# Which engine sums the last two expert rows of each step, and when

## The chip, the core and the metric

The program runs on one core of one Trainium2 chip. The number is the device time of one execution in microseconds, the median of three runs. Engines are named as in the profile: PE is TensorE, DVE VectorE, ACT ScalarE, POOL GpSimd, SP SyncE.

## What is computed

Three transformer layers over 256 tokens of width 1024: windowed attention, a gated short convolution, and a layer with two attention branches, each followed by a feed-forward layer of retrieved experts, then a last norm. The expert layer is what matters here:

```python
u = jnp.take(expert_u, ic, axis=0)
a = jnp.einsum('td,thkd->thk', xc, u)
w = gc * jax.nn.gelu(a, approximate=False)
v = jnp.take(expert_v, ic, axis=0)
y = jnp.einsum('thk,thkd->td', w, v)
x = x + y
```

Each token takes 8 heads times 16 experts, 128 experts of its own, each a row of 1024 numbers of `u` and 1024 of `v`, in float32.

## The kernel before

The 256 tokens are two tiles of 128 (a token is a partition). A **step** is one tile of one layer, six in all (0 to 5; step s is layer s // 2, tile s % 2). A step has a dense part (norm, mixer, queries, the choice of experts) and a part of 128 **rows**: row k gives each token its k-th expert. Dense work of step s+1 is woven between the rows of step s.

What a row passes through, by the names in the code:

- GpSimd (`pool`) issues an indirect DMA into one of `RING = 7` slots of `ring`, 128 x 2048 numbers, u and v of each token's expert side by side, 1.05 MB. Gather n waits until slot n % 7 is free, so until row n - 7 was summed. Gathers go out in order.
- VectorE (`dot`) multiplies the u half with `h` and sums it.
- ScalarE (`row_weights`) takes the gelu and multiplies by the gate. For a row that TensorE sums, it also writes a diagonal matrix of the weights (`diag`, three buffers).
- Either TensorE (`row`) multiplies the diagonal with the v half and adds it up in two PSUM banks `y`, over the whole step; or VectorE (`add_row`) adds weight times v straight to `x`. Either frees the slot.
- Once a step, VectorE moves TensorE's sums out of PSUM: `move_x`, called X below, adds the two banks to `x`. TensorE's first row of the next step starts the banks afresh and waits for that X.

No order is fixed by hand: `schedule` is a planner in the host's Python that plays the engines through with costs from the table `US`, and writes the list `ORDER` of each engine. It also decides, row by row, which engine sums it (`ADDED` holds VectorE's). `in_tail(n)` names rows that must be VectorE's and whose sum comes behind X. Before the change these are the last `TAIL = 2` rows of the whole program, 126 and 127 of step 5; in the other steps row 127 (and row 0) must be TensorE's, so X comes behind all rows. Weights come by DMAs of SyncE over the same 16 DMA engines, into `wbuf` and other tiles, each when the product that last used the place has ended.

Step s+2 works on the same tile of `x` as step s, so its first norm (`root_mean_square`, kind "mix": a square and sum, then a square root, on ScalarE) waits for X of step s. A square root and the gelu need different tables of ScalarE; the profile shows each change as ACT_TABLE_LOAD.

Of the kernel before, what the change touches and what calls it, by code (L numbers as in the profile page):

```python
# [34 lines left out]
TILES = 2  # L35
LAYERS = 3
STEPS = LAYERS * TILES
# [6 lines left out]
SLOTS = PEER_HEADS * TOPK  # L44
# [4 lines left out]
TAIL = 2  # L49
# [107 lines left out]
def dense(s):  # L157
# [151 lines left out]

    first = normed("mix", (s - 2, "X", "", 0) if s >= TILES else ("x", s))  # L310
    if layer(s) == 0:
        x = window(first)
    elif layer(s) == 1:
# [8 lines left out]
        x = out_products(f)  # L322
    else:
# [31 lines left out]
        x = out_products(turned("mrg1", merged))  # L355
# [197 lines left out]
def in_tail(n):  # L553

    return n >= STEPS * SLOTS - TAIL

# [15 lines left out]
def schedule(planned=None):  # L572


    done = {}
# [119 lines left out]
    def candidates(engine):  # L695
# [27 lines left out]
        if engine == "DVE":  # L723
            g = rows["dots"]
            if g < STEPS * GROUPS and g * GROUP + GROUP - 1 in landed:
                yield landed[g * GROUP + GROUP - 1], 2, ("dot", g)
            if rows["adds"] and (not in_tail(rows["adds"][0][1]) or (STEPS - 1, "X", "", 0) in done):
                yield rows["adds"][0][0], 1, ("add", rows["adds"][0][1])
# [27 lines left out]
    def run(engine, start, item):  # L756
# [24 lines left out]
        elif engine == "DVE" and kind == "add":  # L781
            n = item[1]
            rows["adds"].pop(0)
            free["DVE"] = slot_free[n] = start + US["x"]
            order["DVE"].append((n // SLOTS, "row", "", n % SLOTS))
# [13 lines left out]
        elif engine == "ACT" and kind == "gate":  # L799
# [6 lines left out]
            for n in range(g * GROUP, (g + 1) * GROUP):  # L806
                vector = max(free["DVE"], at) + US["x"] * len(rows["adds"])
                tensor = max(free["PE"], at + 0.4) + US["y"] * len(rows["y"])
                if in_tail(n) or vector + lean < tensor and n % SLOTS not in (0, SLOTS - 1):
                    rows["adds"].append((at + US["hop"], n))  # L810
                    added.add((n // SLOTS, n % SLOTS))
                else:
                    at += 0.4
                    rows["y"].append((at + US["hop"], n))
# [66 lines left out]
def build(nc, xin, wts, keys, gains, small, sinks, convw, pos, rope0, invf, iota, ident, masks, uv, out):  # L881
    ctx = ExitStack()
    with ctx:
# [528 lines left out]
        def _(act):  # L1412
# [80 lines left out]
            def root_mean_square(s, which):  # L1493
                if which == "mix":
                    if s < TILES:
                        act.wait_ge(x_in[s], 16)
                    else:

                        act.wait_ge(x_moved.sem, x_moved.count(s - 2, ""))
                elif which == "ffn":  # L1500
# [3 lines left out]
                else:  # L1504
                    if tile(s) == 1:
                        nc.scalar.activation(st[:, 3:4], epsc[:], ACT.Sqrt)
                        act.wait_ge(x_slot.sem, x_slot.count(s, SLOTS - 1))
                    act.wait_ge(x_moved.sem, x_moved.count(s, ""))
                    if tile(s) == 0:
# [587 lines left out]
```

## Time and profile before

| what | value |
|---|---|
| median of 3 runs | 2309.64 us (2307.52 to 2310.85) |
| the profiled execution: span | 2308.7 us |
| PE busy | 1841.3 us, 80% |
| DVE busy | 1675.2 us, 73% |
| ACT busy | 925.8 us, 40% |
| POOL busy | 910.9 us, 39% |
| DMA | 934.40 MB, mean 405 GB/s |
| rows summed by VectorE | 199 of 768 |

The page gives no other time of the profiled execution than its span, which lies 0.94 us under the median. The slices of the page show the DMA's throughput over the span; the sections on waits and on the chain tell who waits for whom. The boundary between two steps is found in the timeline by X, two instructions of L1817: they start at 447.57, 825.74, 1205.41, 1598.10, 1980.18 and 2297.20 us.

### The profile page before, as it was taken

To read this page: it belongs to the slowest core of one execution; us is meant where nothing else is said; L and a number is where in the kernel's file an instruction comes from. 1 tells how busy PE (TensorE), PEld (TensorE's weight loads), DVE (VectorE), ACT (ScalarE), POOL (GpSimd) and SP (SyncE) were. 2 spreads that over 40 slices of the span, in tenths; PEclk is the share of its full clock that TensorE was granted. 3 is DMA by queue.
4 is the path that set the end of the run, shared out by engine and by line. 5 is a ranking of instruction groups with operands and counts; after the bars stand their busy time and mean duration, and the time that the engine had idled before them with its cause. 6 is when DMAs were issued, how large, how long until landed. Compare 5 with 4: busy or idle time off the path is not lost.

```text
span 2308.7 us, 21113 instructions
## 1 busy us (share of the span) xinstructions
PE 1841.3 (80%) x6222; PEld 940.3 (41%) x6222; DVE 1675.2 (73%) x3634; ACT 925.8 (40%) x2671; POOL 910.9 (39%) x772
## 2 busy tenths in 40 slices
PE   8987787877878777878878767787768788887876
PEld 4552344532646246435423333442334335432222
DVE  3578877878757876778877776688787767786545
ACT  3333663435314432334434442344253623444333
POOL 0234455434533444444335433334434433444342
PEclk9999999999988988999989989999889999999999
DMA  7399999999999999999999999999999999999997
GB/s 316 121 420 421 421 401 421 421 421 414 422 421 407 419 411 420 421 420 410 420 417 409 421 421 421 420 413 385 423 415 422 420 422 420 420 413 422 422 421 315
DMA packets 133368, 934.40 MB, mean 405 GB/s; under 512 B 15694, under 2 KB 16262, under 8 KB 21254
## 3 DMA queue, kind: packets, MB, share of 16 engines
q0 software_dynamic: 110592, 805.36, 84.4%
q1 hardware_dynamic: 22662, 127.71, 13.4%
q8 instruction: 49, 0.80, 0.1%
q14 instruction: 65, 0.53, 0.1%
HBM read 931.96 MB, written 1.05 MB: 404 GB/s over the span
## 4 chain that ended last, share of the span: by engine, by line
DMA 59%; PE 18%; DVE 9%; ACT 6%; issue 5%; POOL 2%; SPq 1%; DVEq 0%; ACTq 0%; POOLq 0%
DMA ring<-in_uv,idx 55%; PE y L1386 11%; DVE ring L1807 4%; DMA wbuf<-in_wts 4%; PE acc L1265 3%; POOL ring L1157 2%; PE acc L1258 2%; DVE x L1798 2%; ACT diag L1577 1%; ACT wgt L1567 1%; ACT ge L1564 1%; ACT L1564 1%; PE acc L1249 1%; PE acc L1242 1%; SPq L1112 0%
## 5 line engine op out<-in xcount | busy, mean ns | idle before, releaser
L1157 POOL DMA_INDIRECT ring<-in_uv,idx x768 | 910.7, 1186 | 1374.8 <-PE y L1386 943.1
L1386 PE MATMUL y<-ring,diag 128*128 128x512 f32 x2276 | 1150.0, 638 | 350.2 <-ACT diag L1577 337.5
L1807 DVE CUSTOM_DVE_ANT_0 ring<-ring,h 128x1024 f32<-128x1024 f32 x768 | 938.2, 1223 | 433.9 <-DMA ring<-in_uv,idx 431.1
L1386 PEld LDWEIGHTS y<-ring,diag 128*128 128x128 f32 x2276 | 412.5, 197 | 987.9 <-ACT diag L1577 635.7
L1564 ACT ACTIVATE ge<-a 128x1 f32<-128x1 f32 x768 | 155.2, 202 | 1169.7 <-DVE a L1807 1168.2
L1798 DVE SCALAR_TENSOR_TENSOR x<-ring,wgt,x 128x1024 f32<-128x1024 f32 x199 | 255.4, 1284 | 84.7 <-ACT wgt L1567 83.3
L1567 ACT ACTIVATE wgt<-ge,gate 128x1 f32<-128x1 f32 x768 | 226.1, 294 | 25.0
L1577 ACT ACTIVATE diag<-id_s,wgt 128x128 f32<-128x128 f32 x569 | 228.5, 402 | 19.1 <-PE y L1386 0.5
L1265 PE MATMUL acc<-wbuf,fT 128*128 128x512 f32 (+1 forms) x304 | 155.7, 659 | 45.8 <-DMA wbuf<-in_wts 41.9
L1258 PE MATMUL acc<-fT,wbuf 128*128 128x128 f32 x896 | 110.2, 282 | 17.7 <-DMA wbuf<-in_wts 17.6
L1258 PEld LDWEIGHTS acc<-fT,wbuf 128*128 128x128 f32 x896 | 109.1, 198 | 31.4 <-issue 30.3
L1265 PEld LDWEIGHTS acc<-wbuf,fT 128*128 128x128 f32 x304 | 62.9, 215 | 125.9 <-issue 102.5
L1564 ACT ACT_TABLE_LOAD x65 | 83.4, 1283 | 2.6 <-DVE a L1807 1.4
L1258 PEld LDWEIGHTS acc<-fT,wkeep 128*128 128x128 f32 x640 | 75.9, 192 | 12.8 <-issue 12.0
L1258 PE MATMUL acc<-fT,wkeep 128*128 128x128 f32 x640 | 76.4, 275 | 0.0
L1807 DVE DVE_READ_ACCUMULATOR2_ANT a<- 128x1 f32 x768 | 63.5, 83 | 0.0
L1249 PE MATMUL acc<-fT,wkeep 128*128 128x128 f32 x384 | 45.8, 277 | 2.5 <-issue 2.5
L1249 PEld LDWEIGHTS acc<-fT,wkeep 128*128 128x128 f32 x384 | 44.8, 194 | 5.8 <-issue 5.6
L1265 PE MATMUL acc<-wkeep,fT 128*128 128x512 f32 x96 | 43.0, 592 | 0.0
L1552 ACT ACT_TABLE_LOAD x30 | 38.5, 1283 | 0.5
L1242 PE MATMUL acc<-wbuf,fT 128*128 128x512 f32 x64 | 32.4, 648 | 5.5 <-DMA wbuf<-in_wts 4.6
L1370 PE MATMUL sc<-kbuf,qT 128*128 128x128 f32 x192 | 27.6, 283 | 6.0 <-ACT qT L1463 6.0
(187 smaller groups left out, 1280.2 us busy)
## 6 DMA issues: line engine op xcount, KB each, us to landing
wbuf<-in_wts SPq DMA_DIRECT2D x70, 1024.0 KB, 9.7
wkeep<-in_wts SPq DMA_DIRECT2D x22, 1024.0 KB, 17.4
ring<-in_uv,idx POOLq DMA_INDIRECT x768, 13.1
ring<-in_wts SPq DMA_DIRECT2D x6, 1024.0 KB, 12.7
caches<-in_wts SPq DMA_DIRECT2D x6, 1024.0 KB, 10.4
kbuf<-in_keys SPq DMA_DIRECT2D x24, 256.0 KB, 12.9
wbuf<-in_wts SPq DMA_DIRECT2D x4, 832.0 KB, 9.0
whalf<-in_wts SPq DMA_DIRECT2D x3, 1024.0 KB, 23.0
```

Source lines behind the costliest of these rows:

```text
L1157: nc.gpsimd.indirect_dma_start(ring[:, n % RING, :], None, uv[layer(s)], bass.IndirectOffsetOnAxis(ap=idx[:, tile(s), k:k + 1], axis=0),). ...
L1242: mm = nc.tensor.matmul(bank[:], fT[:, t, part + 4 * (name[:3] == "brb"), :], w[:, first:first + BLK], start=(part == 0), stop=(part == 3))
L1249: mm = nc.tensor.matmul(bank[:, j * P:(j + 1) * P], w[:, k % 4 * BLK + j * P:k % 4 * BLK + (j + 1) * P], fT[:, t, k, :], start=(k == 0 and ...
L1258: mm = nc.tensor.matmul(bank[:, j * P:(j + 1) * P], w[:, first:first + P], fT[:, t, k, :], start=(k == 0 and j == 0), stop=(k == KT - 1 an ...
L1265: mm = nc.tensor.matmul(bank[:, 0:cols], fT[:, t, k, :], w[:, k % 4 * cols:(k % 4 + 1) * cols], start=(k == 0), stop=(k == KT - 1))
L1386: mm = nc.tensor.matmul(y[half][:], diag[:, (d - 1) % DIAGS, :], ring[:, n % RING, D + half * BLK:D + (half + 1) * BLK], start=(k == y_end ...
L1552: e = nc.scalar.activation(gate[:, tile(s), c:c + TOPK], best[:, i, :], ACT.Exp, bias=nbest[:, i:i + 1], accum_out=bsum[:, i:i + 1])
L1564: mark(nc.scalar.activation(ge[:, c0:c0 + GROUP], a[:, c0:c0 + GROUP], ACT.Gelu))
L1567: last = nc.scalar.activation(wgt[:, c0 + i:c0 + i + 1], ge[:, c0 + i:c0 + i + 1], ACT.Copy, scale=gate[:, tile(s), k0 + i:k0 + i + 1])
L1577: nc.scalar.activation(diag[:, (d - 1) % DIAGS, :], id_s[:], ACT.Copy, scale=wgt[:, c0 + i:c0 + i + 1]).then_inc(diags.sem, 1)
L1798: v.scalar_tensor_tensor(xs, ring[:, n % RING, D:2 * D], wgt[:, n % ACOLS:n % ACOLS + 1], xs, ALU.mult, ALU.add).then_inc(x_slot.sem, 1)
L1807: ins = v.tensor_tensor_reduce(u, u, h[:, tile(s), :], 1.0, 0.0, ALU.mult, ALU.add, a[:, c:c + 1])
```

## The change

`in_tail` now holds for the last two rows of every step. So rows 126 and 127 of each step are VectorE's, X of a step waits for the first 126 alone, and both sums come behind it. What waited for X of step s - 2 to find `x` complete (the first norm of step s, the last norm) now waits for the sum of row 127 instead. The condition that kept row 127 on TensorE goes.

```diff
--- before.py
+++ after.py
@@ -307,7 +307,7 @@
         for b in LATE[layer(s)][n:n + 1] * tile(s):
             best(s - 1, b, kinds or ("topA", "topB", "topC"))
 
-    first = normed("mix", (s - 2, "X", "", 0) if s >= TILES else ("x", s))
+    first = normed("mix", (s - 2, "row", "", SLOTS - 1) if s >= TILES else ("x", s))
     if layer(s) == 0:
         x = window(first)
     elif layer(s) == 1:
@@ -552,7 +552,7 @@
 
 def in_tail(n):
 
-    return n >= STEPS * SLOTS - TAIL
+    return n % SLOTS >= SLOTS - TAIL
 
 
 def slot_first(n):
@@ -724,7 +724,7 @@
             g = rows["dots"]
             if g < STEPS * GROUPS and g * GROUP + GROUP - 1 in landed:
                 yield landed[g * GROUP + GROUP - 1], 2, ("dot", g)
-            if rows["adds"] and (not in_tail(rows["adds"][0][1]) or (STEPS - 1, "X", "", 0) in done):
+            if rows["adds"] and (not in_tail(rows["adds"][0][1]) or (rows["adds"][0][1] // SLOTS, "X", "", 0) in done):
                 yield rows["adds"][0][0], 1, ("add", rows["adds"][0][1])
             s = rows["X"]
             summed = [n for n in range(s * SLOTS, (s + 1) * SLOTS) if not in_tail(n)]
@@ -781,7 +781,7 @@
         elif engine == "DVE" and kind == "add":
             n = item[1]
             rows["adds"].pop(0)
-            free["DVE"] = slot_free[n] = start + US["x"]
+            free["DVE"] = slot_free[n] = done[n // SLOTS, "row", "", n % SLOTS] = start + US["x"]
             order["DVE"].append((n // SLOTS, "row", "", n % SLOTS))
         elif engine == "DVE" and kind == "X":
             s = item[1]
@@ -806,7 +806,7 @@
             for n in range(g * GROUP, (g + 1) * GROUP):
                 vector = max(free["DVE"], at) + US["x"] * len(rows["adds"])
                 tensor = max(free["PE"], at + 0.4) + US["y"] * len(rows["y"])
-                if in_tail(n) or vector + lean < tensor and n % SLOTS not in (0, SLOTS - 1):
+                if in_tail(n) or vector + lean < tensor and n % SLOTS:
                     rows["adds"].append((at + US["hop"], n))
                     added.add((n // SLOTS, n % SLOTS))
                 else:
@@ -1496,7 +1496,7 @@
                         act.wait_ge(x_in[s], 16)
                     else:
 
-                        act.wait_ge(x_moved.sem, x_moved.count(s - 2, ""))
+                        act.wait_ge(x_slot.sem, x_slot.count(s - 2, SLOTS - 1))
                 elif which == "ffn":
                     if s == 0:
                         nc.scalar.activation(st[:, 3:4], epsc[:], ACT.Sqrt)
@@ -1504,8 +1504,7 @@
                 else:
                     if tile(s) == 1:
                         nc.scalar.activation(st[:, 3:4], epsc[:], ACT.Sqrt)
-                        act.wait_ge(x_slot.sem, x_slot.count(s, SLOTS - 1))
-                    act.wait_ge(x_moved.sem, x_moved.count(s, ""))
+                    act.wait_ge(x_slot.sem, x_slot.count(s, SLOTS - 1))
                     if tile(s) == 0:
                         act.wait_ge(h_ready.sem, h_ready.count(STEPS - 1, "ffn"))
                     else:
```

The planner writes a new order from there on. The first difference is at the end of step 0: behind it every engine's list is another one, though built by the same rules; VectorE now has 202 rows.

On VectorE, at the fourth boundary (end of step 3), before: the dots of rows 0 and 1 of step 4 stand between pieces of the choice of experts, ahead of X (L1817). `ring,a<-ring,h` is a dot.

```order
L1763 TENSOR_TENSOR pT<-sm,iota_s 128x1024
L1807 ISA ring,a<-ring,h 128x1024
L1807 ISA a 128x1
L1807 ISA ring,a<-ring,h 128x1024
L1807 ISA a 128x1
L1769 TENSOR_TENSOR pT<-pT,tf 128x1024
L1771 TENSOR_REDUCE sm<-pT 128x64
L1817 TENSOR_TENSOR x<-x,y 128x512 x2
L1807 ISA ring,a<-ring,h 128x1024
L1807 ISA a 128x1
```

And now, from the dot of row 126 on; L1816 is X, L1797 the sum of a row:

```order
L1806 ISA ring,a<-ring,h 128x1024
L1806 ISA a 128x1
L1806 ISA ring,a<-ring,h 128x1024
L1806 ISA a 128x1
L1816 TENSOR_TENSOR x<-x,y 128x512 x2
L1797 SCALAR_TENSOR_TENSOR x<-ring,wgt,x 128x1024 x2
L1806 ISA ring,a<-ring,h 128x1024
L1806 ISA a 128x1
L1806 ISA ring,a<-ring,h 128x1024
L1806 ISA a 128x1
```

X has moved ahead of the dots of step 4, and the two sums with it; the choice of experts has gone behind them.

On ScalarE, at the second boundary (end of step 1), before, from the weights of row 0 of step 2 on: `ge` is a row's gelu, L1515 and L1522 are the norm's square and root.

```order
L1564 ACTIVATE ge<-a 128x1
L1567 ACTIVATE wgt<-ge,gate 128x1
L1577 ACTIVATE diag<-id_s,wgt 128x128
L1564 ACTIVATE ge<-a 128x1
L1567 ACTIVATE wgt<-ge,gate 128x1
L1515 ACTIVATE h,st<-x 128x1024
L1522 ACT_TABLE_LOAD
L1522 ACTIVATE st<-st,epsc 128x1
L1564 ACT_TABLE_LOAD
L1564 ACTIVATE ge<-a 128x1
L1567 ACTIVATE wgt<-ge,gate 128x1
L1577 ACTIVATE diag<-id_s,wgt 128x128
```

And now, from the square on:

```order
L1514 ACTIVATE h,st<-x 128x1024
L1563 ACTIVATE ge<-a 128x1
L1566 ACTIVATE wgt<-ge,gate 128x1
L1576 ACTIVATE diag<-id_s,wgt 128x128
L1563 ACTIVATE ge<-a 128x1
L1566 ACTIVATE wgt<-ge,gate 128x1
L1563 ACTIVATE ge<-a 128x1
L1566 ACTIVATE wgt<-ge,gate 128x1
L1576 ACTIVATE diag<-id_s,wgt 128x128
L1521 ACT_TABLE_LOAD
L1521 ACTIVATE st<-st,epsc 128x1
L1563 ACT_TABLE_LOAD
```

The root with its two table loads now stands behind the third row of the new step, not ahead of it.

## Rows read from the trace of the kernel before

**Rows 1.** Page, throughput in 40 slices of the span, and the DMA total

```profile
GB/s 316 121 420 421 421 401 421 421 421 414 422 421 407 419 411 420 421 420 410 420 417 409 421 421 421 420 413 385 423 415 422 420 422 420 420 413 422 422 421 315
...
DMA packets 133368, 934.40 MB, mean 405 GB/s; under 512 B 15694, under 2 KB 16262, under 8 KB 21254
```

**Rows 2.** Busy time in given stretches; last columns granted TensorE clock, DMA share, GB/s

```profile
834.00:846.00 12.00, 12.00 (x63) 8.04 (x62) 8.93 (x12) 4.35 (x14) 7.05 (x6) 0.94 0.97 365
1192.00:1222.00 30.00, 23.93 (x48) 9.00 (x48) 23.45 (x59) 13.67 (x43) 13.56 (x12) 0.94 0.99 399
1594.00:1614.00 20.00, 14.99 (x32) 5.96 (x31) 16.55 (x28) 11.12 (x30) 9.75 (x9) 0.91 0.84 330
1976.00:2000.00 24.00, 20.29 (x88) 11.92 (x87) 18.25 (x47) 11.00 (x29) 9.37 (x10) 1.00 1.02 422
104.00:2292.00 2188.00, 1744.52 (x5852) 884.79 (x5850) 1621.18 (x3479) 888.27 (x2576) 904.48 (x763) 0.95 1.01 417
```

**Rows 3.** Page, the chain that ended last, and GpSimd's costliest wait

```profile
DMA 59%; PE 18%; DVE 9%; ACT 6%; issue 5%; POOL 2%; SPq 1%; DVEq 0%; ACTq 0%; POOLq 0%
...
L1157 POOL DMA_INDIRECT ring<-in_uv,idx x768 | 910.7, 1186 | 1374.8 <-PE y L1386 943.1
```

**Rows 4.** Timeline, GpSimd (start us, us, what), gathers at the fourth step boundary

```profile
1585.99 0.94 POOL L1157 DMA_INDIRECT ring<-in_uv,idx  x1 [1.86 <-PE y L1386]
...
1602.94 1.05 POOL L1157 DMA_INDIRECT ring<-in_uv,idx  x1 [6.35 <-PE y L1386]
```

**Rows 5.** Timeline, VectorE, fourth step boundary

```profile
1581.45 1.22 DVE L1807 CUSTOM_DVE_ANT_0 ring<-ring,h 128x1024 f32<-128x1024 f32 x1
...
1589.57 1.23 DVE L1807 CUSTOM_DVE_ANT_0 ring<-ring,h 128x1024 f32<-128x1024 f32 x1 [1.01 <-DMA ring<-in_uv,idx]
...
1592.51 1.22 DVE L1807 CUSTOM_DVE_ANT_0 ring<-ring,h 128x1024 f32<-128x1024 f32 x1
...
1598.10 1.28 DVE L1817 TENSOR_TENSOR x<-x,y 128x512 f32<-128x512 f32 x2
...
1609.86 1.22 DVE L1807 CUSTOM_DVE_ANT_0 ring<-ring,h 128x1024 f32<-128x1024 f32 x1
```

**Rows 6.** Timeline, TensorE, fourth step boundary

```profile
1586.88 1.98 PE L1386 MATMUL y<-ring,diag 128*128 128x512 f32 x4 [1.16 <-ACT diag L1577]
...
1599.43 12.27 PE L1386 MATMUL y<-ring,diag 128*128 128x512 f32 x24 [4.57 <-DVE x L1817]
```

**Rows 7.** One line's instructions: duration ns min/median/max, first and last start us

```profile
L1798 DVE SCALAR_TENSOR_TENSOR x<-ring,wgt,x x199: 1274/1285/1301, 132.6 to 2301.7; 128x1024 f32<-128x1024 f32 x199
```

**Rows 8.** Timeline, third step boundary, VectorE, TensorE and GpSimd

```profile
1200.36 1.21 DVE L1807 CUSTOM_DVE_ANT_0 ring<-ring,h 128x1024 f32<-128x1024 f32 x1
...
1202.62 1.22 DVE L1807 CUSTOM_DVE_ANT_0 ring<-ring,h 128x1024 f32<-128x1024 f32 x1 [1.04 <-DMA ring<-in_uv,idx]
...
1206.75 8.83 PE L1386 MATMUL y<-ring,diag 128*128 128x512 f32 x16 [2.14 <-DVE x L1817]
...
1210.11 0.94 POOL L1157 DMA_INDIRECT ring<-in_uv,idx  x1 [4.29 <-PE y L1386]
```

**Rows 9.** Timeline, second step boundary, VectorE, ScalarE, TensorE and GpSimd

```profile
819.61 1.23 DVE L1807 CUSTOM_DVE_ANT_0 ring<-ring,h 128x1024 f32<-128x1024 f32 x1 [0.72 <-DMA ring<-in_uv,idx]
...
828.28 1.28 ACT L1522 ACT_TABLE_LOAD   x1
...
832.20 3.58 PE L1386 MATMUL y<-ring,diag 128*128 128x512 f32 x4 [3.14 <-ACT diag L1577]
...
836.05 0.94 POOL L1157 DMA_INDIRECT ring<-in_uv,idx  x1 [4.46 <-PE y L1386]
```

**Rows 10.** Timeline, fifth step boundary, VectorE, GpSimd and ScalarE

```profile
1974.08 1.22 DVE L1807 CUSTOM_DVE_ANT_0 ring<-ring,h 128x1024 f32<-128x1024 f32 x1
...
1983.78 0.94 POOL L1157 DMA_INDIRECT ring<-in_uv,idx  x1 [3.94 <-PE y L1386]
...
1984.32 1.28 ACT L1564 ACT_TABLE_LOAD   x1
```

## The prediction

> **What bounds the kernel.** I read the throughput first. The wire is full at 420 to 422 GB/s in most slices of the span [rows 1]. The 934.40 MB at 421 GB/s need 2219 us, so of the span of 2308.7 us only some 89 are not full wire. The first two slices (316 and 121 GB/s, each of 57.7 us) hold 14 + 41 of them and the last slice (315) 15: the start, before the first row can be asked for, and the end, after the last gather. The change reaches neither: the order differs only from the end of step 0 on, and step 5 already had its last two rows behind X. What it can touch lies in between, where the mean is 417 GB/s over 2188 us [rows 2]: (421 - 417) / 421 x 2188 = 21 us, less by about the same rule from the slices (19). The chain that ended last says the same: DMA 59% [rows 3]. TensorE and VectorE matter only where they let the wire run dry.
>
> How they do that: GpSimd waits mostly for TensorE's row, that is for a free slot of the ring [rows 3]. So the second view is the throughput at the step boundaries, where X stands. With lost time as (421 - GB/s) / 421 x length: second boundary 56 / 421 x 12 = 1.6 us, third 22 / 421 x 30 = 1.6, fourth 91 / 421 x 20 = 4.3, fifth (422 GB/s) none [rows 2]; weights are still on the wire around the first and fifth. The three together are 7.5 us, **the most that this change can give at its own places**, 0.3% of the time. The other 12 to 13 us are dips elsewhere.
>
> **The price of a late slot.** One gather of 1.05 MB takes 1.05 / 0.421 = 2.49 us of wire, seven slots 17.4 us. A row that waits for nothing has its slot asked for again 4.54 us after its dot began (dot at 1581.45, gather at 1585.99) [rows 4, 5]. Row 0 of step 4 took 1592.51 to 1602.94, 10.4 us, so 5.9 us late, and the boundary lost 4.3: 0.73 us lost for each us of lateness [rows 2, 4, 5]. Row 0 of step 3 took 1202.62 to 1210.11, 7.5 us, 2.95 late, and lost 1.6: 0.54 for each [rows 2, 8]. These two rates are my prices.
>
> **Why they were late.** At the fourth boundary, two dots and two pieces of expert choice stood ahead of X, which started at 1598.10 though the dot of row 127 had begun at 1589.57 [rows 5]. TensorE idled 4.57 us for X, and its first row then took 3.5 us (1599.43 to the gather at 1602.94), against 1.75 for the next ones ((12.27 - 3.5) / 5) [rows 4, 6]. The granted clock there has a mean of 0.91 [rows 2]: after the idle time TensorE was for a while at the lower of its two levels, 1.2 and not 2.4 GHz. The third boundary shows the same with 2.14 us idle: 3.4 us for the first row, then 1.8 [rows 8].
>
> **The change part by part, at each boundary.** Removed: two rows of TensorE (1.8 us each) and their two diagonals on ScalarE. Added on VectorE: two sums of 1.285 us [rows 7]. X (1.28 us for both halves [rows 5]) stays and goes ahead of the next dots. Nothing of this work costs wire, so its busy time is priced at nothing; its cover is the ring's slack, and if that is gone each us costs 0.54 to 0.73. The planner's total moves only from 199 to 202 rows on VectorE, +3 x 1.285 = 3.9 us in 2300, hidden.
>
> What counts is when slot 0 of the new step comes free. Now VectorE's queue is dot 127, X, sum, sum, dot 0. From the start of dot 127: 1.2 + 1.2 + 2 x 1.28 = 5.0 us to the start of dot 0 (if X waits for nothing: row 125 was on TensorE at 1586.88, done before the dot of 127 began [rows 5, 6]), then 4.54 us to the next gather, or 6.2 if TensorE's first row is at the lower clock, since 3.5 replaces 1.8. TensorE now idles longer, from row 125 to row 0, about three rows of wire, 7 us, so I take 6.2.
> - Fourth: 1589.57 + 5.0 + 6.2 = 1600.8 instead of 1602.94, 2.1 earlier x 0.73 = **-1.6 us** (bounds: -4.3, all of it, and 0).
> - Third: X waited for only one short piece before. 1200.36 + 5.0 + 6.2 = 1211.6 instead of 1210.11, 1.5 later x 0.54 = **+0.8** (bounds -1.6 and 1.5 x 0.73 = +1.1) [rows 8].
> - Second: 819.61 + 5.0 + 4.54 to 6.2 = 829.2 to 830.8, about as before. But the dip there belongs to the gather at 836.05, for which GpSimd idled 4.46 us: TensorE's third row waited for its diagonal behind the norm's root and two table loads of 1.28 us, and then took 3.58 us [rows 9]. In the new order that row's weights stand ahead of the root. I take half of the dip back: **-0.8** (bounds -1.6 and +1.1, the third boundary's worst).
> - Fifth: 1974.08 + 5.0 = 1979.1, when the sum of row 127 ends. Now ScalarE's square, root and two table loads (1.25 + 1.28 + 0.3 + 1.28 = 4.1 us, by the load at 1984.32 and its neighbours) stand ahead of the first weights: 1983.2, + 0.9 for weights and diagonal, + 1.8 + 0.3 = 1986.2 instead of 1983.78, 2.4 later [rows 10]. The wire is full there [rows 2] with more in its queue than rows: **+0.3** (bounds 0 and 2.4 x 0.54 = +1.3).
> - First: weights are on the wire, X moves up: 0.
>
> The two sums keep their own slots longer: that of row 126 to 4.0 us after dot 127 began, that of row 127 to 5.0. Against 4.54 for an undisturbed row this is under 2.5 us late (row 126 began a row earlier), below row 0 in the same boundary, so it adds nothing of its own.
>
> **Sum:** -1.6 + 0.8 - 0.8 + 0.3 = -1.3 us. The span of 2308.7 is 0.94 under the median of 2309.64, and I carry that over: **2308.3 us**. A measurement of this kernel can tell 0.2%, 4.6 us, from no change.
>
> **The rivals.**
> 1. *The forecast*: part of the fourth dip goes, the third grows, near zero. Own range 2305 to 2312. For: the same arithmetic gives the lateness of the profiled rows. Chance 0.50.
> 2. *All boundary dips go*: lateness of 2 to 4 us is swallowed by the ring and only the 5.9 of before was too much. -7.5: 2302.1. For: the long hold at the fourth is the only one beyond 8 us. Against: 2.95 us late at the third already fell to 399 GB/s over 30 us [rows 2, 8]. Chance 0.16. The Trainium skill ("DMA: Bandwidth & Descriptors", Anatomy of one DMA) puts a gather issued by GpSimd at 2.0 us plus its bytes at 436 GB/s, an estimate of 4.4 us here. Here a gather issued into the emptied wire at 1602.94 reached its dot 6.9 us later [rows 4, 5], so the trace does not agree; by the page the ring's slack would be 2.5 us larger, the third boundary should have lost nothing before, and the sum would be this rival's.
> 3. *TensorE's clock, slower than before*: the mechanism is the longer idle time at the second, third and fourth boundary, where no dense product fills it. If TensorE comes back at the lower level for three rows instead of one, that is 2 x 1.75 = 3.5 us more lateness at each, x 0.73 = 2.5, three times 7.6: 2315.9. It decides from some 2 us lost more per boundary. For: after 3.14 us of idle time a row took 3.58 us [rows 9]. Against: both boundaries shown were back at 1.8 us with the second row [rows 6, 8], and 3.5 us per row against 2.49 of wire is caught up fast. Chance 0.08. The Trainium skill ("TensorE: Matmul & The Clock Gate", Why this matters for your kernels) warns against pauses between bursts of matmuls for this reason; it speaks against this change, and the rows agree that the first row pays.
> 4. *The rest of the order decides*: the planner has rewritten all of it behind step 0, so the 13 us of dips elsewhere fall differently. Half of them is 6.5: 2301.8 or 2314.8. For: such dips stand at many places [rows 1]. Against: same rules, same costs. Chance 0.26, of which 0.09 faster, 0.09 within, 0.08 slower.
>
> That the change does not do what it says is excluded by the order shown.
>
> **How the numbers follow.** Faster: 0.16 + 0.09 = 0.25. Slower: 0.08 + 0.08 = 0.16. Within 0.2%: 0.50 + 0.09 = 0.59. The range takes in rival 2 and reaches towards 3 and 4: 2302.0 to 2314.5; the likeliest case's own is 2305 to 2312.
>
> **What would show it.** Right: X starts within 2 us of the end of the dot of row 127 at the third and fourth boundary; GpSimd's longest wait at the fourth falls from 6.35 us to about 4; throughput over the 20 us there rises from 330 to some 360 GB/s, falls a little at the third, and the first row of a step takes about 3.5 us on TensorE. Wrong: a fourth boundary at 420 GB/s (rival 2), several rows of 3.5 us in a line (rival 3), or boundaries as forecast beside another total (rival 4). A time outside 2302 to 2314.5 would mean that something else than the wire's gaps was moved.

## The result and the profile after

The changed kernel takes 2313.12 us, the median of 15 runs (2310.63 to 2315.33). The kernel before, timed beside it, takes 2309.64 (15 runs, 2306.32 to 2311.00). The ratio is 1.0016, with a 95% interval of 1.0009 to 1.0023: 3.5 us slower, less than 0.2%, but not by chance. The forecast was 2308.3, 1.3 us faster. The time lies in the stated range of 2302.0 to 2314.5, but above the kernel before and not below it.

The profiled execution has a span of 2310.5 us, 2.6 under the median. Its page gives the throughput in 40 slices, the chain that ended last, and three groups of instructions:

```profile
GB/s 315 135 420 421 422 413 421 420 416 416 416 421 405 421 413 421 421 421 412 420 401 417 421 421 421 420 406 406 421 421 420 419 368 420 420 421 420 422 421 321
...
DMA 55%; PE 20%; DVE 9%; ACT 7%; issue 5%; POOL 2%; SPq 1%; DVEq 0%; ACTq 0%; POOLq 0%
...
L1157 POOL DMA_INDIRECT ring<-in_uv,idx x768 | 914.8, 1191 | 1372.4 <-PE y L1386 926.5
L1386 PE MATMUL y<-ring,diag 128*128 128x512 f32 x2264 | 1163.3, 648 | 347.2 <-ACT diag L1576 343.8
...
L1797 DVE SCALAR_TENSOR_TENSOR x<-ring,wgt,x 128x1024 f32<-128x1024 f32 x202 | 259.3, 1284 | 80.8 <-ACT wgt L1566 77.0
```

The wire (the 16 DMA engines' throughput) still bounds the kernel [rows 1, 3], and VectorE's 202 sums take 1.284 us each, as before. But one slice stands out, the 33rd: 368 GB/s between neighbours of 419 and 420. Before, no slice between the third and the 39th was below 385 [rows 1]. That slice covers 1848 to 1906 us, and no step ends there.

The stretches of [rows 2] in the changed kernel, and around the new dip (granted TensorE clock, DMA share and GB/s stand last):

```profile
834.00:846.00 12.00, 9.97 (x64) 7.87 (x65) 9.12 (x12) 3.96 (x13) 7.35 (x6) 1.00 0.98 396
1192.00:1222.00 30.00, 18.62 (x38) 7.58 (x37) 24.05 (x52) 12.23 (x37) 15.38 (x12) 0.83 0.96 374
1594.00:1614.00 20.00, 15.86 (x30) 6.63 (x31) 16.72 (x35) 15.13 (x39) 9.45 (x8) 0.84 0.98 383
1976.00:2000.00 24.00, 20.57 (x107) 13.29 (x106) 20.12 (x37) 13.67 (x33) 11.53 (x9) 1.00 1.02 421
1848.00:1880.00 32.00, 27.98 (x64) 11.95 (x62) 23.72 (x37) 7.61 (x25) 10.40 (x10) 0.93 0.82 323
104.00:2292.00 2188.00, 1758.47 (x5821) 895.09 (x5819) 1621.56 (x3478) 884.40 (x2567) 907.84 (x761) 0.93 1.01 417
```

At the boundaries this profile went much as forecast, in part by luck, as several profiles show further down: the fourth rose from 330 to 383 GB/s (forecast 360), the third fell from 399 to 374 ("a little"), the second rose from 365 to 396, the fifth stayed. In lost time, by the prediction's own formula, the fourth now has 1.8 us, the third 3.3 and the second 0.7: 5.8 where it was 7.5. Time in which the wire could have moved more is called dry wire from here on. So the places of the change gave 1.7 us in this profile, and (421 - 323) / 421 x 32 = **7.4 us went at a place that the prediction did not look at**. Before, the same stretch was full:

```profile
1848.00:1880.00 32.00, 27.63 (x62) 11.74 (x61) 25.27 (x39) 7.56 (x25) 10.87 (x11) 0.89 1.01 422
```

What happened there is in GpSimd's and VectorE's timelines. The changed kernel, with the gathers of rows 95 and 96 of step 4, the dots of rows 91 and 95, the instruction that writes the indices of rows 96 to 127, the dot of row 96, and the wire in two stretches:

```profile
1850.25 1.93 POOL L1157 DMA_INDIRECT ring<-in_uv,idx  x1 [4.68 <-DVE x L1797]
...
1853.73 0.94 POOL L1157 DMA_INDIRECT ring<-in_uv,idx  x1 [0.30 <-issue]
1870.85 0.94 POOL L1157 DMA_INDIRECT ring<-in_uv,idx  x1 [16.18 <-DVE idx L1775]
...
1854.96 1.22 DVE L1806 CUSTOM_DVE_ANT_0 ring<-ring,h 128x1024 f32<-128x1024 f32 x1 [1.21 <-DMA ring<-in_uv,idx]
...
1869.24 1.23 DVE L1806 CUSTOM_DVE_ANT_0 ring<-ring,h 128x1024 f32<-128x1024 f32 x1 [1.01 <-DMA ring<-in_uv,idx]
...
1870.39 0.19 DVE L1775 SCALAR_TENSOR_TENSOR idx<-sm 128x32 uint32<-128x32 f32 x1
...
1878.54 1.23 DVE L1806 CUSTOM_DVE_ANT_0 ring<-ring,h 128x1024 f32<-128x1024 f32 x1 [0.32 <-DMA ring<-in_uv,idx]
...
1852.00:1860.00 8.00, 7.96 (x19) 3.08 (x18) 6.14 (x10) 2.79 (x10) 2.06 (x3) 1.00 0.93 346
1864.00:1876.00 12.00, 11.15 (x26) 4.47 (x24) 6.44 (x11) 1.80 (x6) 3.93 (x5) 1.00 0.57 209
```

And before, with the dots of rows 91 and 95:

```profile
1853.86 0.94 POOL L1157 DMA_INDIRECT ring<-in_uv,idx  x1 [0.30 <-issue]
1862.48 0.94 POOL L1157 DMA_INDIRECT ring<-in_uv,idx  x1 [7.68 <-DVE idx L1776]
...
1860.89 1.22 DVE L1807 CUSTOM_DVE_ANT_0 ring<-ring,h 128x1024 f32<-128x1024 f32 x1
1862.03 0.19 DVE L1776 SCALAR_TENSOR_TENSOR idx<-sm 128x32 uint32<-128x32 f32 x1
...
1876.30 1.22 DVE L1807 CUSTOM_DVE_ANT_0 ring<-ring,h 128x1024 f32<-128x1024 f32 x1
```

The index of row 96 comes out of the choice of experts, four pieces that VectorE does between dots. In the planned order the last stood behind the dot of row 91 before; now it stands behind that of row 95. VectorE's planned list around it, before and now (dot and row: the dot and the sum of that row; topC3: the pieces; branch: step 5's dense part):

```
before: dot89 branch branch topC3.0 dot90 topC3.1 dot91 topC3.2 topC3.3 dot92 row92
now:    dot93 branch branch topC3.0 dot94 topC3.1 dot95 topC3.2 topC3.3 branch branch dot96 row96
```

The index is written 8.4 us later. That isn't four rows at 2.49 us: from the dot of row 91 to that of row 95 it took 14.3 us here (15.4 before), since VectorE has the choice and dense work between them, and row 91 came 5.9 us earlier. Before, GpSimd waited 7.68 us for the index and the wire stayed full. Now it waits 16.18, and the wire has run dry: (421 - 209) / 421 x 12 = 6.0 us of dry wire from 1864 to 1876. The other 1.4 us, from 1852 to 1860, go ahead of that wait; a little before them the gather at 1850.25 had waited 4.68 us for a sum.

How the boundaries look now, in the timelines of VectorE, GpSimd and TensorE at the fourth, and of TensorE at the third:

```profile
1587.59 1.23 DVE L1806 CUSTOM_DVE_ANT_0 ring<-ring,h 128x1024 f32<-128x1024 f32 x1 [1.25 <-DMA ring<-in_uv,idx]
1588.74 1.28 DVE L1816 TENSOR_TENSOR x<-x,y 128x512 f32<-128x512 f32 x2
1590.17 2.67 DVE L1797 SCALAR_TENSOR_TENSOR x<-ring,wgt,x 128x1024 f32<-128x1024 f32 x2
1592.76 1.22 DVE L1806 CUSTOM_DVE_ANT_0 ring<-ring,h 128x1024 f32<-128x1024 f32 x1
...
1591.72 1.93 POOL L1157 DMA_INDIRECT ring<-in_uv,idx  x1 [4.58 <-DVE x L1797]
...
1599.07 0.94 POOL L1157 DMA_INDIRECT ring<-in_uv,idx  x1 [3.14 <-PE y L1386]
1600.79 1.26 POOL L1157 DMA_INDIRECT ring<-in_uv,idx  x1 [0.78 <-PE y L1386]
...
1595.21 14.01 PE L1386 MATMUL y<-ring,diag 128*128 128x512 f32 x28 [9.28 <-ACT diag L1576]
...
1205.50 12.46 PE L1386 MATMUL y<-ring,diag 128*128 128x512 f32 x24 [9.46 <-ACT diag L1576]
```

X starts 1.15 us after the dot of row 127 does. The dot of row 0 follows 5.17 us after that dot (forecast 5.0), and the next gather for its slot 6.31 us later still (forecast 6.2). GpSimd's longest wait at the boundary is 4.58 us ("about 4"). TensorE idled 9.3 us and then did seven rows in 14.0 us; the gathers that wait for these rows go out 3.9 us after TensorE began and then 1.72 us later, so the first row took about 3.5 and each other 1.75. It paid once. The granted clock at the third boundary is 0.83 over 30 us where it was 0.94.

### The profile page after: what moved, and what is told of

Its sections match the earlier page's. It is cut to its first block, busy times and chain, and to the rows that moved or that the text cites. A ratio compares the mean times of both kernels' runs of the same rounds, so it can differ in the third digit from the quotient of the medians.

```text
span 2310.5 us, 21087 instructions
## 1 busy us (share of the span) xinstructions
PE 1856.2 (80%) x6210; PEld 951.1 (41%) x6210; DVE 1677.8 (73%) x3637; ACT 924.8 (40%) x2668; POOL 915.0 (40%) x772
## 2 busy tenths in 40 slices
DMA packets 133368, 934.40 MB, mean 404 GB/s; under 512 B 15694, under 2 KB 16262, under 8 KB 21254
## 4 chain that ended last, share of the span: by engine, by line
DMA 55%; PE 20%; DVE 9%; ACT 7%; issue 5%; POOL 2%; SPq 1%; DVEq 0%; ACTq 0%; POOLq 0%
DMA ring<-in_uv,idx 50%; PE y L1386 12%; DMA wbuf<-in_wts 4%; DVE ring L1806 4%; PE acc L1265 3%; POOL ring L1157 2%; DVE x L1797 2%; ACT diag L1576 2%; ACT wgt L1566 1%; ACT L1563 1%; PE acc L1258 1%; PE acc L1249 1%; ACT ge L1563 1%; PE acc L1242 1%; PE tp L1315 1%
## 5 line engine op out<-in xcount | busy, mean ns | idle before, releaser
L1386 PE MATMUL y<-ring,diag 128*128 128x512 f32 x2264 | 1163.3, 648 | 347.2 <-ACT diag L1576 343.8
L1386 PEld LDWEIGHTS y<-ring,diag 128*128 128x128 f32 x2264 | 418.4, 201 | 989.9 <-ACT diag L1576 600.1
L1797 DVE SCALAR_TENSOR_TENSOR x<-ring,wgt,x 128x1024 f32<-128x1024 f32 x202 | 259.3, 1284 | 80.8 <-ACT wgt L1566 77.0
L1566 ACT ACTIVATE wgt<-ge,gate 128x1 f32<-128x1 f32 x768 | 226.2, 294 | 25.2
L1258 PEld LDWEIGHTS acc<-fT,wkeep 128*128 128x128 f32 x640 | 75.1, 192 | 10.3 <-issue 9.6
L1424 ACT ACTIVATE fT<-tp 128x512 f32<-128x512 f32 x36 | 20.7, 593 | 31.7 <-PE tp L1315 31.1
## 6 DMA issues: line engine op xcount, KB each, us to landing
caches<-in_wts SPq DMA_DIRECT2D x6, 1024.0 KB, 11.5
```

The lines of the kernel that those rows point to most:

```text
L1258: mm = nc.tensor.matmul(bank[:, j * P:(j + 1) * P], w[:, first:first + P], fT[:, t, k, :], start=(k == 0 and j == 0), stop=(k == KT - 1 an ...
L1386: mm = nc.tensor.matmul(y[half][:], diag[:, (d - 1) % DIAGS, :], ring[:, n % RING, D + half * BLK:D + (half + 1) * BLK], start=(k == y_end ...
L1566: last = nc.scalar.activation(wgt[:, c0 + i:c0 + i + 1], ge[:, c0 + i:c0 + i + 1], ACT.Copy, scale=gate[:, tile(s), k0 + i:k0 + i + 1])
L1797: v.scalar_tensor_tensor(xs, ring[:, n % RING, D:2 * D], wgt[:, n % ACOLS:n % ACOLS + 1], xs, ALU.mult, ALU.add).then_inc(x_slot.sem, 1)
```

## The experiments

Two theories. **The late index**: the loss is the wait of GpSimd for the indices of rows 96 to 127. **The boundaries**: the two sums behind X hold slots longer than the forecast said, and cost something at each boundary. Each ratio below is to the kernel before as it was timed beside that run (median 2308.81 us for the three runs with the four pieces alone and the one with X and the sums, 2309.34 for the pieces as before, the sums, both, and X alone, 2308.75 for the four planned again); it can differ by some 0.0003 from the quotient of the medians, and a run of 7 to 11 executions leaves it uncertain by about 0.001. The helper used for moving one piece of the choice:

```python
def behind(item, row):
    line = ORDER["DVE"]
    line.remove(item)
    line.insert(line.index((row // SLOTS, "dot", "", row % SLOTS)) + 1, item)
```

### The four pieces alone

In the changed kernel, ahead of where a gather wants them; and in the kernel before, moved to where the changed kernel has them.

```diff
# changed kernel, index early
+for piece, row in ((3, 91), (2, 89), (1, 88), (0, 87)):
+    behind((4, "topC", "3", piece), 4 * SLOTS + row)
# kernel before, index late
+for piece, row in ((3, 95), (2, 95), (1, 94), (0, 93)):
+    behind((4, "topC", "3", piece), 4 * SLOTS + row)
# kernel before, index early
+for piece, row in ((3, 88), (2, 86), (1, 85), (0, 84)):
+    behind((4, "topC", "3", piece), 4 * SLOTS + row)
```

Index early in the changed kernel:

> The changed kernel, with one hand edit in VectorE's list: the four last pieces of the choice of experts for rows 96 to 127 of step 4 stand behind the dots of rows 87, 88, 89 and 91, not 93, 94, 95 and 95. Theory 1 (late index): the time that the change lost is the 7.5 us in which the wire runs dry before gather 96 of step 4, because that index now comes four rows later. Then GpSimd's wait of 16.2 us for it goes, no dip is left at about 1852 to 1876 us, and the time is 2313.1 - 7.5 = 2305.6 us (2304.5 to 2307). Theory 2 (the boundaries): the two sums behind X keep more slots of the ring at once, five times over, and the late index only shows it; the loss turns up elsewhere and the time stays at 2312 to 2314.

Index late in the kernel before:

> The kernel before, with only the opposite edit: the same four pieces of step 4 stand behind the dots of rows 93, 94, 95 and 95 of step 4, where the changed kernel has them, not 89, 89, 90 and 91. No boundary is touched. Theory 1: GpSimd waits some 16 us for the index instead of 7.7, the wire runs dry for 6 to 7.5 us, and the time is 2315.6 to 2317.1 us. Theory 2: weights on the wire cover it, 2309 to 2310.5.

Index early in the kernel before:

> The kernel before, with the same four pieces of step 4 behind the dots of rows 84, 85, 86 and 88, so that GpSimd does not wait for the index at row 96 at all. In the profile of before that wait is 7.7 us, but the throughput shows no dip there. If only dry wire costs, the time stays at 2309.6 (2308.8 to 2310.3). If GpSimd's wait costs by itself, through a thinner queue later, it falls by 1 to 3 us.

Measured: late in the kernel before, 2315.16 us, ratio 1.0025 (1.0014 to 1.0036). This one edit of four small pieces costs the kernel before as much as the change did or more; theory 1 had 2315.6 to 2317.1. But the wait for the index is 24.78 us, not the 16 expected. GpSimd's gather, the dot of that row, and the stretch:

```profile
1877.63 0.94 POOL L1168 DMA_INDIRECT ring<-in_uv,idx  x1 [24.78 <-DVE idx L1787]
...
1883.03 1.23 DVE L1818 CUSTOM_DVE_ANT_0 ring<-ring,h 128x1024 f32<-128x1024 f32 x1 [3.89 <-DMA ring<-in_uv,idx]
...
1848.00:1880.00 32.00, 25.55 (x57) 10.63 (x56) 22.52 (x35) 6.67 (x22) 6.25 (x5) 0.90 0.79 321
```

Early in the kernel before, where the wait of 7.68 us goes without a dry wire to fill: 2308.17, ratio 0.9999 (0.9990 to 1.0008), nothing, as expected if only dry wire costs. The cover, the time for which the wire goes on without new gathers, can be read from two waits for this index: from the gather of row 95 it ran dry after some 13 us in the changed kernel (1853.73 to about 1866.5), after some 20 in the kernel before with the index late (1851.91 to about 1872). So the cover isn't one number; weights share the wire, and what sets it was not tested.

Early in the changed kernel: 2310.84, ratio to the kernel before 1.0010 (1.0001 to 1.0019), so only some 1.5 us of the 3.5 came back. That is between the two theories' ranges (2304.5 to 2307, 2312 to 2314). The wait for the index is gone, but GpSimd waits elsewhere, as its timeline and VectorE's show:

```profile
1852.29 1.93 POOL L1168 DMA_INDIRECT ring<-in_uv,idx  x1 [7.55 <-DVE x L1808]
...
1849.61 1.22 DVE L1781 TENSOR_REDUCE sm<-pT 128x64 f32<-128x1024 f32 x1
1850.75 2.66 DVE L1808 SCALAR_TENSOR_TENSOR x<-ring,wgt,x 128x1024 f32<-128x1024 f32 x2
```

The pieces now stand ahead of two sums that free slots. The wire loses 4.3 us there instead of 7.4.

### The pieces where the kernel before has them, and the sums moved

```diff
# changed kernel, index as before
+for piece, row in ((3, 91), (2, 91), (1, 90), (0, 89)):
+    behind((4, "topC", "3", piece), 4 * SLOTS + row)
# changed kernel, the sum of row 126 + k behind dot k of the next step
+for s in range(STEPS - 1):
+    for k in range(TAIL):
+        line.remove((s, "row", "", SLOTS - TAIL + k))
+        line.insert(line.index((s + 1, "dot", "", k)) + 1, (s, "row", "", SLOTS - TAIL + k))
...
```

(On ScalarE the norm's square goes behind the weights of row 1, since it waits for the last sum.)

The pieces alone:

> The changed kernel, its four last pieces of the choice of experts for row 96 of step 4 behind the dots of rows 89, 90, 91 and 91, as the kernel before has them, and ahead of the sum of row 90, not of those of rows 86 and 88 as in e1_index_early (there these sums came late and left a dip of 4.4 us of its own). Theory 1 (late index): GpSimd waits 5 to 8 us for the index, no dip over 1.5 us is left between 1840 and 1880 us, and the ratio to before falls from 1.0016 by 7 us in 2310 to 0.9986 (0.997 to 1.000). Theory 2 (the boundaries carry the loss, e3_boundaries_by_hand measured 1.0009): it stays at 1.0005 to 1.001, since only the share of the index goes.

The sums alone:

> The changed kernel, its boundaries alone edited: the sum of row 126 stands behind the dot of row 0 of the next step, that of row 127 behind the dot of row 1 (and ScalarE's square, which waits for the sum of row 127, behind the weights of row 1). The dot of row 0 starts 2.6 us sooner, and TensorE, which idled 9.3 us at the fourth boundary, idles 6.7. If row 0 and TensorE's idle time set the loss of a boundary, three boundaries lose 0.7 us less each: ratio 1.0016 - 2 us in 2310 = 1.0007 (1.000 to 1.0012). If what counts is how long all slots of the boundary are held together, the two late sums give back what row 0 gains, and the ratio stays at 1.0012 to 1.002.

Both:

> The edits of e5_index_as_before and e6_sums_behind_dots together. If both causes are real and separate their gains add: ratio 0.9977 (0.996 to 0.999), faster than both kernels. If one only shows the other, it is the better of the two.

Measured: pieces alone 2311.80, ratio 1.0011 (1.0002 to 1.0020). Sums alone 2313.42, 1.0021 (1.0012 to 1.0030). Both 2310.74, 1.0006 (0.9997 to 1.0015). The pieces alone come out where theory 2 had them (1.0005 to 1.001), not at theory 1's 0.9986, and both together far from the 0.9977; the sums alone come out just above the range of their second case. Moving the sums gains nothing; that the slots of rows 126 and 127 lose what the dot of row 0 gains is the likely reason, not shown.

With the pieces back the dip at the index is 0.75 us, and a new one of 4.1 us stands at 1884 to 1900 us. TensorE, VectorE and GpSimd there:

```profile
1878.47 1.12 PE L1253 MATMUL acc<-wbuf,fT 128*128 128x512 f32 x2 [3.51 <-DMA wbuf<-in_wts]
...
1884.76 0.69 DVE L1970 SCALAR_TENSOR_TENSOR qk<-qk,acc 128x512 f32<-128x512 f32 x1 [13.65 <-PE acc L1253]
...
1891.04 1.67 POOL L1168 DMA_INDIRECT ring<-in_uv,idx  x1 [6.85 <-DVE x L1808]
```

VectorE stood 13.65 us for a product of step 5's dense part, whose weights came late, and the dots and sums behind it waited. The planner had put that dense part 2 to 4 rows later in the changed kernel; with one group of pieces taken out of it by hand, the rest no longer fits the wire. So neither experiment that moves the pieces back undoes the late index without other harm. That needed other runs (below).

### X and the sums moved

The kernel before with its own lists; X of steps 0 to 4 directly behind the dot of row 127, with both sums behind it, and then X alone.

```diff
+for s in range(5):
+    line = ORDER["DVE"]
+    line.remove((s, "X", "", 0))
+    at = line.index((s, "dot", "", SLOTS - 1)) + 1
+    line[at:at] = [(s, "X", "", 0)] + [(s, "row", "", k) for k in range(SLOTS - TAIL, SLOTS)]
+    for k in range(SLOTS - TAIL, SLOTS):
+        ORDER["PE"].remove((s, "y", "", k))
+        ADDED.add((s, k))
...
```

(ScalarE's norm waits for the sum of row 127 then.)

For X alone the list inserted is X, and rows 126 and 127 stay where the kernel before has them.

With the sums:

> The change without the planner: the lists of the kernel before, and in steps 0 to 4 by hand X right behind the dot of row 127, the two sums behind X, and the rows taken from TensorE. All other instructions keep their order. Theory 1: the boundaries alone are worth what they were in the changed kernel's profile (fourth -2.6, third +2.0, second -0.2), so 2308.8 us (2307.5 to 2310), and GpSimd's wait for the index of row 96 stays near 7.7 us. Theory 2: the boundaries carry the loss, 2311.5 or more.

X alone:

> The kernel before, with X of steps 0 to 4 moved right behind the dot of row 127 and nothing given to VectorE: rows 126 and 127 stay TensorE's. X then waits for TensorE's row 127, about 3 us in which VectorE stands, and the choice pieces that stood ahead of X come behind it. This is what the change's two sums are meant to fill. TensorE idles some 3 to 4 us instead of 9 to 10. If TensorE's idle time and lower clock are what the boundaries cost, this beats e3_boundaries_by_hand (1.0009) and comes to 0.9995 (0.9988 to 1.0003). If VectorE's time is what counts, it is as slow as that one or slower, 1.0008 to 1.0016.

Measured: with the sums 2310.62, ratio 1.0009 (1.0000 to 1.0018). X alone 2311.07, 1.0006 (0.9997 to 1.0015). Both lie between the ranges of their theories. By hand no gain appears. At the fourth boundary a piece of the choice stood between the sums and the dot of row 0, as VectorE shows:

```profile
1590.24 2.67 DVE L1817 SCALAR_TENSOR_TENSOR x<-ring,wgt,x 128x1024 f32<-128x1024 f32 x2
...
1593.48 1.23 DVE L1782 TENSOR_TENSOR pT<-sm,iota_s 128x1024 f32<-128x1024 f32 x1
1594.62 1.22 DVE L1826 CUSTOM_DVE_ANT_0 ring<-ring,h 128x1024 f32<-128x1024 f32 x1
```

X alone waits for TensorE's last rows, and then the dots wait for X. This is what the sums on VectorE avoid:

```profile
1588.13 1.23 DVE L1826 CUSTOM_DVE_ANT_0 ring<-ring,h 128x1024 f32<-128x1024 f32 x1 [1.01 <-DMA ring<-in_uv,idx]
1595.18 1.28 DVE L1836 TENSOR_TENSOR x<-x,y 128x512 f32<-128x512 f32 x2 [5.81 <-PE y L1400]
1598.18 1.22 DVE L1826 CUSTOM_DVE_ANT_0 ring<-ring,h 128x1024 f32<-128x1024 f32 x1
```

### The rule for some steps, planned again

The clean way to take one part of the change: the planner's rule for chosen steps, so that every list fits itself. (The last step has the rule in each, as in both kernels.)

```diff
+TAILED = (3, 5)            # or (0, 1, 2, 5), (2, 3, 5), (1, 3, 5)
 def in_tail(n):
-    return n % SLOTS >= SLOTS - TAIL
+    return n // SLOTS in TAILED and n % SLOTS >= SLOTS - TAIL
...
```

(Where a step isn't in the list, row 127 stays TensorE's and the norm waits for X, as in the kernel before.)

The fourth boundary alone:

> The planner plans again, with the new rule for the step that ends at the fourth boundary (and, as before, for the last) alone. Its order puts the choice of experts for rows 96 to 127 of step 4 behind dots 88, 89, 90, 90 (93, 94, 95, 95 in the changed kernel) and leaves the third boundary as it was. Theory A (the changed kernel's loss is the late choice, less a gain at the fourth boundary): 2307.5 to 2309.5, no wire below 350 GB/s between 1852 and 1880 us, the fourth boundary's dip at 4 us or less. Rival B (held slots at the boundaries cost whatever the order of the rest, as when moved by hand, +1.8): 2310.5 to 2312.

The first three:

> Planned again with the new rule for the steps that end at the first three boundaries and the last. The choice of experts for rows 96 to 127 of step 4 comes behind dots 87, 88, 89, 89, and the fourth boundary has the old order (its order of X aside). Theory A: the third boundary's loss of 2.0 us and nothing else, 2310.5 to 2312, third boundary's dip 3 to 4 us as in the changed kernel. Rival B: the same sum within 1 us, so this run tells only whether the third boundary's dip is there without the late choice. If it comes out at 2309.6 or below, the third boundary's dip costs nothing.

Third and fourth:

> Planned again with the new rule for the steps that end at the third and fourth boundaries and the last. The choice for rows 96 to 127 of step 4 is as late as in the changed kernel (93, 94, 95, 95). Theory A: within 1 us of the changed kernel, 2312 to 2314.5, with its dip of 7 to 9 us near 1852 to 1880 us. Rival C (the loss lies in the boundaries one and two or in what they moved): 2309 to 2310.5.

Second and fourth:

> Planned again with the new rule for the steps that end at the second and fourth boundaries and the last. The choice for rows 96 to 127 of step 4 comes behind dots 87, 88, 89, 89, the third boundary has the old order but for one piece, and at the fourth two pieces of the choice lie between dots 126 and 127. Theory A: 2307.5 to 2310, no dip between 1852 and 1880 us. Rival B (moved sums cost at every boundary, +0.4 each by hand): 2310.3 to 2311.5.

Measured: fourth alone 2309.37, ratio 1.0000 (0.9991 to 1.0009). First three 2309.38, 1.0002 (0.9993 to 1.0011). Third and fourth 2312.97, 1.0019 (1.0010 to 1.0028). Second and fourth 2309.90, 1.0005 (0.9996 to 1.0014). The stretch of the index in the first, the second and the third of them:

```profile
1848.00:1880.00 32.00, 25.32 (x61) 10.05 (x59) 24.54 (x38) 7.26 (x25) 10.44 (x9) 1.00 1.01 423
```

```profile
1848.00:1880.00 32.00, 24.75 (x60) 10.24 (x60) 22.78 (x35) 6.88 (x23) 10.28 (x10) 1.00 1.01 423
```

```profile
1848.00:1880.00 32.00, 27.95 (x62) 11.59 (x62) 23.45 (x36) 7.07 (x23) 10.36 (x10) 0.91 0.82 318
...
1870.40 0.93 POOL L1159 DMA_INDIRECT ring<-in_uv,idx  x1 [15.60 <-DVE idx L1783]
```

Theory A holds for all but the first three, which came out at its "2309.6 or below": that dip costs nothing that shows. The fourth boundary's change alone costs nothing that can be measured, nor do the first three together, the third among them (the third was not run alone); the third and the fourth together cost what the whole change costs, with the same wait for the same index. Between fourth alone and third and fourth, the dry wire differs by 6.6 us at the index and by 1.0 us or less at each boundary and elsewhere (table below). And with the index late in the kernel before no boundary was touched. So the loss is the late index's; what the boundaries add can't be told from nothing (X and the sums: 1.0009, 1.0000 to 1.0018). Where the two indices of step 4 stand in VectorE's list, counted as the row whose dot is the last ahead of them: the one near the fourth boundary behind row 4 before, row 6 with the third or the fourth boundary changed, row 8 with both; the one for rows 96 to 127 behind row 91, then 89 or 90, then 95. In these orders two rows of delay at the first of them came out as none at the second, four as four.

All kernels side by side. Dry wire is the sum of (421.5 - GB/s) / 421.5 x 4 us over windows of 4 us, from one profile each: the second boundary is 808 to 860 us, the third 1184 to 1240, the fourth 1580 to 1620, the index 1836 to 1904, the total 104 to 2288.

| kernel | second | third | fourth | index | elsewhere | total | ratio |
|---|---|---|---|---|---|---|---|
| before | 1.5 | 2.5 | 4.4 | 0.0 | 12.7 | 21.1 | 1 |
| before, index early | 1.4 | 3.3 | 3.9 | 1.0 | 12.5 | 22.0 | 0.9999 |
| fourth alone | 0.3 | 3.4 | 3.3 | 1.2 | 11.9 | 20.1 | 1.0000 |
| first three | 2.5 | 3.4 | 1.7 | 1.7 | 10.8 | 20.0 | 1.0002 |
| second and fourth | 0.1 | 3.3 | 2.8 | 0.6 | 13.9 | 20.7 | 1.0005 |
| X alone by hand | 4.7 | 2.3 | 7.4 | 0.1 | 8.8 | 23.3 | 1.0006 |
| both moved (pieces, sums) | 1.6 | 2.7 | 2.1 | 5.4 | 11.4 | 23.3 | 1.0006 |
| by hand with sums | 2.4 | 4.9 | 4.7 | 0.3 | 12.9 | 25.2 | 1.0009 |
| changed, index early | 2.2 | 3.6 | 4.0 | 4.3 | 10.3 | 24.4 | 1.0010 |
| changed, index as before | 2.0 | 3.6 | 2.9 | 4.8 | 10.8 | 24.1 | 1.0011 |
| **changed** | 1.3 | 3.4 | 1.8 | 7.4 | 11.5 | 25.4 | 1.0016 |
| third and fourth | 1.3 | 3.2 | 2.4 | 7.8 | 11.5 | 26.2 | 1.0019 |
| changed, sums behind dots | 0.5 | 3.5 | 2.1 | 9.2 | 10.7 | 25.9 | 1.0021 |
| before, index late | 1.1 | 3.7 | 3.6 | 9.0 | 11.4 | 28.7 | 1.0025 |

The kernels that lose under 2 us in the index stretch have ratios up to 1.0009, those that lose 7 us or more there 1.0016 and above; the three with 4.3 to 5.4 us have 1.0006 to 1.0011, so single neighbours in this list are not told apart. None is faster than the kernel before, so there is no version to prefer to it.

## Why the prediction was wrong

**The reading of the bound was right.** The wire decides: every kernel moves the same 934.40 MB, so a span is their 2217 us at 421.5 GB/s plus its dry wire. X moved as said, and the arithmetic for row 0 (5.0 and 6.2 us) was measured as 5.17 and 6.31.

**The step that failed** is "Nothing of this work costs wire, so its busy time is priced at nothing", together with rival 4's "Against: same rules, same costs". The sum has terms for the boundaries alone and none for the choice of experts that the sums push back. What the planner moved elsewhere was treated as chance, of either sign, with 0.08 for slower. The runs showed in its place 7.4 us of dry wire at row 96 of step 4 in the changed kernel, 6.0 of it in the wait for a late index; the same four pieces made late in the kernel before cost 5.8 to 6.4 us of time. The sign could have been foreseen. Among the waits of GpSimd before stands one that the prediction never read:

```profile
POOL ring L1157 <- DVE idx L1776: 103.5, 2, 95.8
```

One wait of 95.8 is the start; the other is 7.7 us in the middle of step 4. The planned order of the changed kernel puts the last piece behind dot 95 instead of 91. Four rows of 2.49 us would be 10 us more, by this estimate; 8.4 us was measured, but the same four rows in the kernel before made the index 15.1 us later (written at 1877.17 instead of 1862.03), as rows took longer there. How much of such a delay ends as dry wire depends on the cover, which the profile before doesn't show. The prediction spoke of the choice of experts at the fourth boundary, but not of what its delay does to the later choice behind it.

**What 7.4 us of dry wire cost in time.** Less than itself: third and fourth against fourth alone has 6.6 us more at the index and 3.6 to 4.4 us more time (by the medians and by the ratios); index late in the kernel before has 9.0 more and 5.8 to 6.4 more time. Within one pair of profiles the account closes, since the bytes are the same: third and fourth has a span 2.8 us longer than fourth alone, 6.1 us more dry wire from 104 to 2288 us, 2.8 less before 104 us and some 0.5 less at the end. Where the rest returns over many executions isn't settled. The stretch before 104 us varied from 51.6 to 56.0 us of dry wire between these profiles, more than the difference sought. It may also be that the seven gathers issued in a row after the stall cover small gaps that come later: elsewhere the kernels with the late index have 10.7 to 11.5 us, the first five of the table 10.8 to 13.9. This is argued, not shown.

**The terms of the sum**, now from several profiles of each order rather than one:
- Fourth, forecast -1.6: the old order lost 4.4, 3.9 and 3.6 us (three profiles), the new one 1.8, 4.0, 2.9, 3.3 and 2.4: means 4.0 and 2.9, so -1.1. With the first three planned again, where the sums are not moved there but one piece less stands ahead of X, the same boundary lost 1.7. The size was about right, but one boundary in one profile is uncertain by 1 us or more, so the two rates of 0.54 and 0.73, each from one row, had no such accuracy.
- Third, +0.8: old 2.5, 3.3, 3.7, 3.4, new 3.4, 3.6, 3.6, 3.4, 3.2: +0.2. The profile before was a low draw (2.5 in this table's stretch, 1.6 in the narrower one of the prediction).
- Second, -0.8: old 1.5, 1.4, 1.1, 0.3, 1.3 (mean 1.1), new 1.3, 2.2, 2.0, 2.5 and, with the second and fourth alone, 0.1 (mean 1.6): +0.5, the other sign, but with a scatter of 0.1 to 2.5 neither sign is shown.
- Fifth, +0.3: the wire stayed full at 421 GB/s: 0.

Together -0.4 where -1.3 was forecast; that the profile of the changed kernel had -1.7 was luck. "So it adds nothing of its own", on the two sums, was too easy: the gather at 1591.72 waited 4.58 us for a sum, ahead of any row of the new step, and moving the sums behind the dots of the new step changed the third and fourth boundary by 0.1 and 0.3 us only. That all slots around a boundary count, and not row 0's alone, fits this; it isn't shown.

**The rivals.** Rival 2 (all dips go) fell: the third kept 3.3 us. Its page's rule, a gather in 4.4 us by the Trainium skill ("DMA: Bandwidth & Descriptors", Anatomy of one DMA), can't be judged by the 6.9 us of the prediction: the dot at 1609.86 shows no wait for its gather, as VectorE had other work until then, so the data may have been there earlier. Two dots that did wait for theirs, after gathers into an empty wire, began 5.4 us (1877.63 to 1883.03) and 7.7 us (1870.85 to 1878.54) after the issue. Both are above the page's 4.4, but the next gathers followed every 1.25 us and shared the wire. Rival 3 (TensorE's clock) fell: after 9.3 us of idle time one row was slow, as the seven rows in 14.0 us show. Rival 4, given 0.08 in its slower half, came true, with a mechanism that it did not name. The line "boundaries as forecast beside another total (rival 4)" is what the profile showed.

## What to carry to other kernels

When a planner writes the order anew, look up every deadline it can miss, not only the place of the edit. List the waits of the bounding queue by their releaser, take each that is already above zero, and count in the new order by how many rows its producer moved. That tells where to look and the sign. It is not yet a price: four rows were 8.4 us in one kernel and 15.1 in another, and the cover was 13 and 20 us. And test a part of such a change by letting the planner plan for that part: items moved by hand in a finished order opened a new gap here (4.3 us in one run, 4.1 in another) that hid what had been gained.

## What was unexpected

- A wait of GpSimd of 7.68 us on the bounding queue cost nothing (taken away: ratio 0.9999), and 8.5 us more of it went with 6.0 us of dry wire. Between the two the wire ran out of queued work; by the changed kernel's 13 us, the kernel before had some 4 us left.
- Two changes that each cost nothing that can be measured (the fourth boundary at 1.0000, the first three at 1.0002) cost 1.0019 where the third and fourth meet, through one list.
- The same boundary with the same order lost 1.8 to 4.0 us of wire in different profiles. A term of 1 us can't be read from one profile.
